# Two transformer blocks on one core: all four channel pairs of a depthwise convolution on VectorE

**Trace summary.** One profiled execution on the slowest core, in us unless ns is written; L12 is line 12 of the kernel. 1 busy time (PEld: TensorE's weight loads), 2 busy tenths in 40 slices (PEclk: granted clock), 3 DMA queues, 4 the chain that ended last, 5 costly groups with the idle time before them and its releaser, 6 DMA issues.

```text
span 2631.2 us, 35008 instructions
## 1 busy us (share of the span) xinstructions
PE 2585.5 (98%) x14868; PEld 2261.3 (86%) x14868; DVE 1619.7 (62%) x1687; ACT 1225.3 (47%) x1424; POOL 280.6 (11%) x282
## 2 busy tenths in 40 slices
PE   6999999999999999999999999999999999999998
PEld 5989998888998888989877988888888888888887
DVE  6555566555455575699765455555577764577754
ACT  3444444344443455554554344334455543455543
POOL 3600020110000020171000000000011100001100
PEclk8999999999999999999999999999999999999999
DMA  6566545554445756545555556666555555655553
GB/s 215 177 214 208 165 139 178 178 191 162 157 161 192 264 184 224 173 155 193 180 186 172 185 167 200 205 203 221 191 184 189 192 181 189 202 181 188 181 191 144
DMA packets 352891, 490.70 MB, mean 186 GB/s; under 512 B 8416, under 2 KB 227168, under 8 KB 352224
## 3 DMA queue, kind: packets, MB, share of 16 engines
q1 hardware_dynamic: 340976, 463.96, 52.6%
q10 hardware_dynamic: 10736, 21.37, 2.5%
q0 software_dynamic: 1024, 3.15, 0.4%
HBM read 484.25 MB, written 4.19 MB: 186 GB/s over the span
## 4 chain that ended last, share of the span: by engine, by line
PE 93%; DVE 5%; ACT 1%; DMA 0%; issue 0%; SPq 0%; DVEq 0%; ACTq 0%
PE bank L597 23%; PE bank L599 23%; PE bank L598 23%; PE bank L660 13%; PE bank L661 6%; DVE conv_y L1808 2%; DVE w_lo L1432 1%; DVE sq L1668 1%; PE bank L763 1%; PE bank L750 0%; PE bank L822 0%; PE bank L845 0%; DMA x<-x 0%; PE bank L714 0%; PE bank L748 0%; PE bank L881 0%
## 5 line engine op out<-in xcount | busy, mean ns | idle before, releaser
L1432 DVE TENSOR_TENSOR w_lo<-w_raw,w_hi 128x2048 fp32r<-128x2048 f32 (+1 forms) x442 | 1003.1, 2271 | 741.7 <-ACT w_hi L913 741.4
L913 ACT ACTIVATE w_hi<-w_raw 128x2048 fp32r<-128x2048 f32 (+2 forms) x445 | 837.7, 1885 | 667.4 <-PE bank L599 532.8
L660 PE MATMUL bank<-hn,w_hi 128*128 128x512 f32 x1408 | 498.1, 399 | 0.1
L661 PE MATMUL bank<-hn,w_lo 128*128 128x256 f32 x1408 | 395.4, 281 | 0.0
L660 PEld LDWEIGHTS bank<-hn,w_hi 128*128 128x128 f32 x1408 | 264.6, 188 | 66.4 <-DVE hn L1906 0.4
L597 PE MATMUL bank<-h_hi,w_hi 128*128 128x256 f32 x1040 | 297.8, 286 | 15.4 <-DVE h_lo L1436 15.4
L599 PE MATMUL bank<-h_hi,w_lo 128*128 128x256 f32 x1040 | 295.4, 284 | 0.0
L598 PE MATMUL bank<-h_lo,w_hi 128*128 128x256 f32 x1040 | 295.4, 284 | 0.0
L661 PEld LDWEIGHTS bank<-hn,w_lo 128*128 128x128 f32 x1408 | 266.0, 189 | 0.1
L597 PEld LDWEIGHTS bank<-h_hi,w_hi 128*128 128x128 f32 x1040 | 200.6, 193 | 17.4 <-issue 9.6
L598 PEld LDWEIGHTS bank<-h_lo,w_hi 128*128 128x128 f32 x1040 | 200.8, 193 | 0.0
(11 more groups left out here) (365 smaller groups left out, 4578.9 us busy)
## 6 DMA issues: line engine op xcount, KB each, us to landing
w_raw<-w_in SPq DMA_DIRECT2D x168, 1024.0 KB, 5.0
w_raw<-w_up SPq DMA_DIRECT2D x88, 1024.0 KB, 5.1
w_raw<-w_down SPq DMA_DIRECT2D x40, 1024.0 KB, 5.0
w_raw<-w_merge SPq DMA_DIRECT2D x32, 1024.0 KB, 5.4
w_raw<-w_nsa_out SPq DMA_DIRECT2D x16, 1024.0 KB, 5.1
w_raw<-w_out SPq DMA_DIRECT2D x16, 1024.0 KB, 5.1
w_raw<-w_mem_kv SPq DMA_DIRECT2D x16, 1024.0 KB, 5.4
w_raw<-w_o SPq DMA_DIRECT2D x16, 1024.0 KB, 5.1
```

What stands on the lines that cost most here:

```text
L660: e.matmul(bank[:, :], hi[:, kk, cols], mv.both[:, a + kk, :], start=a + kk == 0, stop=True, skip_group_check=True)
L661: m = e.matmul(bank[:, T:], lo[:, kk, cols], mv.hi[:, a + kk, :], start=False, stop=True, skip_group_check=True)
L913: e.activation(hi, src, ACT.Copy).then_inc(S["w_hi"], 1)
L1432: e.tensor_tensor(lo, src, hi.bitcast(F32), ALU.subtract).then_inc(S["w_lo"], 1)
```

**Timings so far.**

- time, median of 3 runs: 2628.61 us (2626.35 to 2631.8)
- the profiled execution's own time: 2633.1 us
- its span: 2631.2 us
- PE (TensorE matmul) busy: 2585.5 us, 98%
- DVE (VectorE) busy: 1619.7 us, 62%
- ACT (ScalarE) busy: 1225.3 us, 47%
- POOL (GpSimd) busy: 280.6 us, 11%
- share of the chain of waits: PE 93%, DVE 5%, ACT 1%
- of it the line of the taps on VectorE: L1808, 2%
- taps on VectorE, first and last start: 1079.8 and 1257.9 us
- taps on GpSimd, first and last start: 1103.9 and 1194.6 us

**Task.**

```python
def conv_module(u, conv_w, conv_b, ln_g, ln_b):
    a, gt = jnp.split(u, 2, axis=-1)
    h = a * jax.nn.sigmoid(gt)
    h = causal_dwconv(h, conv_w, conv_b)      # each channel with its own 31 taps
    return jax.nn.silu(layernorm(h, ln_g, ln_b))
...
u_conv, qkv, q_mem, gates = jnp.split(xn @ w_in[l], SPLITS, axis=-1)
y_conv = conv_module(u_conv, ...) @ w_conv_out[l]
```

**Change tried.** Pair 1 goes to VectorE like the others. The four pairs are taken in the order 0, 1, 2, 3, as one row of 240 tap instructions, eight beside each of 30 weight tiles (before: 180, six beside each of 30 tiles). ScalarE keeps the first tap with the bias of every chunk. ScalarE's 60 products, GpSimd's 60 additions and the four product buffers go away. The row begins at the same tile and ends at the same tile as before.

```diff
-TAPS_A_SLOT = 6
-CONV_ORDER = (0, 2, 3)
-OTHER_PAIR = 1
+TAPS_A_SLOT = 8
...
-        prod = [at("tap_product", RX + i, [P, T]) for i in range(4)]
...
-        for n, j in enumerate(CONV_ORDER):
-            t = max(t, LAST["glu_g", j])
-            for a in range(60 // TAPS_A_SLOT):
-                place(t + a, "cv_taps", 10 * n + a)
-            t += 60 // TAPS_A_SLOT
-        for a in range(16):
-            place(LAST["glu_g", OTHER_PAIR] + a, "co_taps", a)
+        for a in range(240 // TAPS_A_SLOT):
+            place(t + a, "cv_taps", a)
+        t += 240 // TAPS_A_SLOT
...
 # ScalarE
-            def cv_taps(x):
-                n, a = x // 10, x % 10
-                j = CONV_ORDER[n]
-                if a == 0:
-                    ...
-            def co_taps(a):
-                ...
+            def cv_taps(a):
+                for m in range(TAPS_A_SLOT * a, TAPS_A_SLOT * (a + 1)):
+                    if m % 60 == 0:
+                        j = m // 60
+                        e.wait_ge(S["glu_pad"], 1)
+                        e.wait_ge(S["glu_done"], j + 1)
+                        e.wait_ge(S["tile"], tile_done("mv", 1))
+                        for k in (2 * j, 2 * j + 1):
+                            e.activation(cy[:, k, :], glu[:, k, 0:T], ACT.Identity, bias=vec("conv_b", k),
+                                         scale=vec("conv_w", k * CONV_WIDTH)).then_inc(S["cv_first"], 1)
...
 # VectorE
-            def cv_taps(x):
-                n, a = x // 10, x % 10
-                j = CONV_ORDER[n]
+            def cv_taps(a):
                 for m in range(TAPS_A_SLOT * a, TAPS_A_SLOT * (a + 1)):
-                    tap, c = 1 + m // 2, m % 2
-                    k = 2 * j + c
-                    if m < 2:
-                        e.wait_ge(S["cv_first"], 2 * n + c + 1)
+                    tap, c = 1 + m % 60 // 2, m % 2
+                    k = m // 60 * 2 + c
+                    if m % 60 < 2:
+                        e.wait_ge(S["cv_first"], k + 1)
                     else:
-                        e.wait_ge(S["cv_tap"], 60 * n + m - 1)
+                        e.wait_ge(S["cv_tap"], m - 1)
                     e.scalar_tensor_tensor(cy[:, k, :], glu[:, k, tap:tap + T], vec("conv_w", k * CONV_WIDTH + tap), cy[:, k, :],
                                            ALU.mult, ALU.add).then_inc(S["cv_tap"], 1)
 
             def cv_sum(_):
-                e.wait_ge(S["cv_tap"], 180)
-                e.wait_ge(S["co_add"], 60)
+                e.wait_ge(S["cv_tap"], 240)
...
 # GpSimd
-            def co_taps(a):
-                ...
```

More of the change, by code:

```diff
@@ L133 @@
     mkv a_copy gl_tanh glu_done glu_pad qkv2
-    cv_first cv_tap co_first co_prod co_add cv_sum cv_center cv_sq cv_scale cv_gain cv_tanh cv_silu yc_hi yc_lo
+    cv_first cv_tap cv_sum cv_center cv_sq cv_scale cv_gain cv_tanh cv_silu yc_hi yc_lo
     h2_bias h2_score h2_mask h2_exp h2_prob h2_flip h2_pt h2_val h2_out
@@ L1236, in store_x2 @@
                 e.dma_start(x2_dram, x1).then_inc(S["d_x2"], 16)
-            def cv_taps(x):
-                n, a = x // 10, x % 10
-                j = CONV_ORDER[n]
-                if a == 0:
[L1242 to L1245, removed]
-                        k = 2 * j + c
-                        e.activation(cy[:, k, :], glu[:, k, 0:T], ACT.Identity, bias=vec("conv_b", k),
-                                     scale=vec("conv_w", k * CONV_WIDTH)).then_inc(S["cv_first"], 1)
-            def co_taps(a):
[L1251 to L1265, removed]
+            def cv_taps(a):
[8 more added lines that the diff above has]
+                                         scale=vec("conv_w", k * CONV_WIDTH)).then_inc(S["cv_first"], 1)
             def cv_square(_):
@@ L1394, in _ @@
                      "nm_ms": nm_ms, "nm_std": nm_std, "mn_split": mn_hi, "store_x2": store_x2,
-                     "cv_taps": cv_taps, "co_taps": co_taps, "cv_square": cv_square, "cv_std": cv_std, "cv_gain": cv_gain,
+                     "cv_taps": cv_taps, "cv_square": cv_square, "cv_std": cv_std, "cv_gain": cv_gain,
                      "cv_silu": cv_silu, "cv_silu2": cv_silu2, "h2_exp": h2_exp, "h2_flip": h2_pt, "h2_val": h2_out, "ao_split": ao_hi,
@@ L2009, in ff_out @@
                 e.tensor_tensor(z, z, rstd.unsqueeze(1).broadcast_to([P, 2, T]), ALU.mult).then_inc(S["ff_z"], 1)
-            steps = {"split": split, "kb_add": kb_add, "h1_coef": h1_coef, "mn_split": nm_apply, "glu_pad": glu_pad, "co_taps": co_taps,
+            steps = {"split": split, "kb_add": kb_add, "h1_coef": h1_coef, "mn_split": nm_apply, "glu_pad": glu_pad,
                      "h2_bias": h2_bias}
```

**Estimate beforehand.** TensorE bounds the kernel nearly everywhere, but VectorE does from 1125 to 1200 us; of 11.8 us lost there 11 return, so 2628.6 - 11 = 2617.6 us, range 2611 to 2625.

**Effect.** Run time stayed within half a per cent, down by 0.4%.

The kernel with the change took 2617.51 us (median of 8 runs, 2616.6 to 2621.36); the kernel before took 2627.85 us in the same comparison (8 runs, 2626.27 to 2633.43). The ratio is 0.996 with a 95% interval of 0.9952 to 0.9969: 10.3 us faster, by the interval 8 to 13 us. The profiled execution's span is 2615.1 us.

The account below looks back on a forecast made before the run.

Parts of the forecast that it names:

- the matmuls missing from 1125 to 1200 us: On TensorE: 534 matmuls ran where its earlier rate gives 634; the missing 100 are 11.8 us, nearly all expected back.
- GpSimd's additions: Beside the taps: said to slow VectorE, six taps and a split taking 8.04 us while they run.
- ScalarE's products: ScalarE's 60 products, which the change removes: said to lie off the path; no size given.
- VectorE's tile: Eight taps and a split per weight tile: 8 x 0.41 + 2.29 = 5.57 us, just under TensorE's 5.68.
- the gated products ahead of the convolution: Gated products of pairs 1 to 3, on top in a few VectorE tiles; the lead of two tiles should cover them.
- small waits at the start of the row of taps and at the layer norm: New waits, the layer norm's on a VectorE with no lead left: allowed for by keeping 11 us of 11.8.
- The strongest case for the other side: VectorE at about 6.1 us per tile, 0.4 too much in 30 tiles, loses 12 us: about 2630 us; slower given 0.04.

**Why the prediction was right.**

- **The loss was in one stretch, and it was VectorE's.** The prediction took the matmuls missing from 1125 to 1200 us, 100 or 11.8 us, as what could come back, because TensorE waited there for VectorE's splits. After the change 98 more ran there, 11.6 us, and the layer norm behind the convolution began 11.7 us earlier. The prediction kept 11 us of it and named 2617.6 us; measured were 2617.51, with a gain of 10.3 us between the medians and 8 to 13 us by the interval. That the two agree to 0.1 us is luck: the gain was 0.7 us smaller than forecast, and the kernel before came out 0.8 us faster in this comparison (2627.85 us) than the 2628.6 that the forecast started from.
- **GpSimd's additions were the main cause.** The prediction read it from VectorE alone: six taps and a split (VectorE's part of preparing a weight tile) took 8.04 us while GpSimd added, and 2.46 and 2.29 us later. The 8.04 us belong to one of the slower tiles; the mean of 13 tiles while GpSimd added was 6.84 us, still over TensorE's 5.68, so the conclusion stands. The runs show it from both sides. With only the 60 additions taken out of the kernel before, and ScalarE's products kept, the kernel took 2619.85 us, the whole gain (ratio 0.996, 0.9946 to 0.9974). With 60 additions that nobody reads put beside the changed kernel it took 2638.17 us, 20.7 us more than without them by the medians and 16.8 by the ratios, and VectorE got 21.9 us less of its work done in 92 us.
- **ScalarE's products were nearly off the path; the forecast had them wholly off it.** With the products left out and the additions kept, the kernel took 2627.25 us, a ratio of 0.9988 (0.9978 to 0.9997) to the kernel before, so 0.8 to 5.8 us by the interval went with them. Whether that small rest comes from the products or from the additions being spaced otherwise was not tried.
- **What failed in size: VectorE's tile.** The prediction summed 8 x 0.41 + 2.29 = 5.57 us for eight taps and a split and found VectorE "just under" TensorE's 5.68. A plain tile measured 5.37: the prediction had taken durations, where starts are 0.396 us apart for a tap and 2.20 us for a split. The room is 0.31 us a tile instead of 0.11, and the gated products ahead of the convolution and ScalarE's first taps, for which VectorE waited 1.7 us each, cost TensorE nothing. The prediction also kept 0.8 us for small waits at the start of the row of taps and at the layer norm, on a VectorE without a lead. They did not appear: TensorE waits for nothing from 1080 to 1260 us, so they do not explain why the medians gave 10.3 us and not the 11.6 of the matmuls. Both lie within the interval, and no run parts them.
- **The strongest case for the other side was of the right kind.** It said that eight taps with the gated products and waits could come to about 6.1 us per tile, which would eat the gain, for about 2630 us. Eight taps do not reach that, at 5.37 us; ten do. With the same 240 taps put ten to a tile, a tile took VectorE 6.16 us, and the kernel 2630.25 us, no better than before the change (ratio 1.0005).

The Trainium skill, in "SBUF — State Buffer", section "Who interferes with whom", says that a VectorE instruction with two SBUF inputs contends with a GpSimd instruction that reads SBUF, because its second input comes over a read interface that both share. This case's traces agree as far as they go: taps and splits have two such inputs, and the taps reached 968 ns beside the additions and at most 485 ns in the changed kernel, which has none. The traces do not show the interface itself.

**What to carry to other kernels.**

Work moved from VectorE to GpSimd was not free for VectorE here, where both read SBUF: subtract what VectorE loses to each GpSimd instruction from what the move saves. Here 60 taps on VectorE cost 60 x 0.396 = 23.8 us, and the 60 additions that stood in for them cost VectorE about as much (26.5 us in the kernel before, 21.9 us where they were put back beside the change), with ScalarE's products on top. Spread such a row so that VectorE's work per tile, by the distance of starts, stays under TensorE's tile: 5.37 against 5.68 us was free, 6.16 cost 12.7 us.

**What the runs showed of the hardware.**

- A single GpSimd addition of 128 x 256 floats cost VectorE about 21.9 / 60 = 0.37 us beside the changed kernel, an estimate since two of the 60 lie outside the window. In the kernel before, 82 taps, 14 splits and two gated products of about 0.6 us, worth 64.5 us undisturbed, filled 92 us together with 1.0 us of waiting for ScalarE: 26.5 / 60 = 0.44 us each.
- The two engines took turns. The additions put back beside the change, by duration (ns, min/median/max):

```profile
L1969 POOL TENSOR_TENSOR tap_product<-glu x60: 636/821/5199, 1103.0 to 1200.5; 128x256 f32<-128x256 f32 x60
```

None of them depends on VectorE's taps, and yet the longest, which starts at 1170.60 us, took 5199 ns. VectorE's timeline around it (start us, us, instructions):

```profile
1169.86 3.24 DVE L1784 SCALAR_TENSOR_TENSOR conv_y<-glu,vecs,conv_y 128x256 f32<-128x256 f32 x8
1173.02 2.28 DVE L1410 TENSOR_TENSOR w_lo<-w_raw,w_hi 128x2048 fp32r<-128x2048 f32 x1
1175.22 0.85 DVE L1784 SCALAR_TENSOR_TENSOR conv_y<-glu,vecs,conv_y 128x256 f32<-128x256 f32 x1
```

While that addition was under way, VectorE ran its taps and a split at their undisturbed pace; the addition ended at 1175.80 us, beside the next tap, which took 0.85 us. Counted over the whole row of taps, 57 taps (over 0.6 us) and 3 splits (over 2.5 us) were slow, 60 in all beside 60 additions; in the kernel before it was 51 taps and 7 splits. So the traces look like one slowed VectorE instruction for about each addition, and not like both engines running slowly side by side. What decides whose turn it is, they do not show, and starts and ends on GpSimd are rough in the profile.
- The granted clock fell in stretches where TensorE had gaps: 0.95 from 1175 to 1200 us before, 0.93 from 1125 to 1150 us with the additions put back. With two levels of 1.2 and 2.4 GHz, 0.95 means a tenth of that stretch, 2.5 us, at the lower one. Other stretches with gaps kept 1.00 (1125 to 1175 us before), so a gap did not always bring it down. It stayed at 1.00 in the stretches shown after the change.
